# Attention steps signalled by head, with the softmax share between the two heads' peaks

**Trace summary.** How to read it: one execution, slowest core, us unless ns; L and a number is a source line. 1 busy time by engine, 2 the same in 40 slices (tenths; PEclk the granted TensorE clock), 3 DMA queues, 4 the chain that set the end, 5 groups by cost and what they waited for, 6 DMA issues and landing times.

```text
span 4179.8 us, 54686 instructions
## 1 busy us (share of the span) xinstructions
PE 3958.8 (95%) x21234; PEld 2221.1 (53%) x21264; DVE 2237.8 (54%) x4580; ACT 1082.9 (26%) x2250; POOL 66.7 (2%) x124
## 2 busy tenths in 40 slices
PE   6999998889999999999999999979899999999997
PEld 3545554567555555545555455546675555555553
DVE  3256667546355444554542576674463554445446
ACT  2246553334210000000022465524341100000001
POOL 0000000000000000000000000000000000000000
PEclk9999999999999999999999999989999999999998
DMA  6234111323322231120132121122323111101111
GB/s 226 75 129 141 46 57 44 114 90 126 106 76 91 95 118 61 41 86 31 42 119 82 50 78 50 59 80 106 112 74 121 36 41 41 41 31 67 60 36 61
DMA packets 128066, 327.94 MB, mean 78 GB/s; under 512 B 10816, under 2 KB 61696, under 8 KB 121280
## 3 DMA queue, kind: packets, MB, share of 16 engines
q1 hardware_dynamic: 107968, 268.79, 18.5%
q0 software_dynamic: 9792, 35.86, 2.2%
q10 hardware_dynamic: 10048, 19.80, 1.6%
HBM read 261.42 MB, written 54.47 MB: 76 GB/s over the span
## 4 chain that ended last, share of the span: by engine, by line
PE 80%; DVE 11%; DVEq 3%; ACT 2%; issue 2%; ACTq 1%; DMA 0%; SPq 0%
PE PS L1407 36%; PE PS L867 11%; PE PS L1151 5%; PE PS L1430 4%; DVE big L2048 3%; PE PS L852 2%; DVE big L2051 2%; DVE big L2227 2%; PE PS L976 2%; PE PS L1318 2%; PE PS L1500 1%; DVE hT L2051 1%; PE PS L801 1%; PE PS L1338 1%; PE PS L905 1%
## 5 line engine op out<-in xcount | busy, mean ns | idle before, releaser
L867 PE MATMUL PS<-hT,ring 128*128 128x512 f32 (+1 forms) x2304 | 831.9, 505 | 2.7 <-ACTq L1726 2.7
L867 PEld LDWEIGHTS PS<-hT,ring 128*128 128x128 f32 x2304 | 366.5, 193 | 319.2 <-issue 302.8
L1407 PE MATMUL PS<-hT,ring 128*128 128x512 f32 x832 | 367.5, 593 | 5.6 <-issue 5.6
L1407 PE MATMUL PS<-xT 128*128 128x512 f32 x704 | 309.9, 592 | 3.4 <-DVEq L2804 2.7
L1407 PE MATMUL PS<-hT,xT 128*128 128x512 f32 x704 | 310.8, 594 | 0.0
L1407 PEld LDWEIGHTS PS<-hT,ring 128*128 128x128 f32 x832 | 157.1, 190 | 205.1 <-issue 204.9
L1760 ACT ACTIVATE big<-xT,tk 128x896 bf16<-128x896 f32 (+2 forms) x192 | 231.7, 1207 | 55.4 <-DVEq L2244 43.7
L2227 DVE TENSOR_SCALAR_CACHE_REDUCE big<-xT,tk 128x384 bf16<-128x384 f32 (+5 forms) x262 | 215.1, 821 | 25.8 <-issue 0.5
L1151 PE MATMUL PS<-big,ring 128*128 128x512 f32 x512 | 227.0, 592 | 0.0
L1407 PEld LDWEIGHTS PS<-xT 128*128 128x128 f32 x704 | 133.5, 190 | 172.8 <-issue 167.7
L1571 ACT ACTIVATE big<-big 128x1152 f32<-128x1152 f32 x72 | 83.8, 1163 | 543.5 <-DVEq L2987 529.6
(11 more groups left out here) (393 smaller groups left out, 5307.5 us busy)
## 6 DMA issues: line engine op xcount, KB each, us to landing
big<-in_w_ada SPq DMA_DIRECT2D x80, 512.0 KB, 6.1
ring<-in_w_in SPq DMA_DIRECT2D x54, 512.0 KB, 3.6
scr<-big POOLq DMA_DIRECT2D x40, 576.0 KB, 3.1
ring<-in_w_gate SPq DMA_DIRECT2D x44, 512.0 KB, 3.6
ring<-in_w_up SPq DMA_DIRECT2D x44, 512.0 KB, 4.5
ring<-in_w_out SPq DMA_DIRECT2D x32, 512.0 KB, 3.5
hT<-in_kcache SPq DMA_DIRECT2D x16, 1024.0 KB, 6.5
hT<-in_vcache SPq DMA_DIRECT2D x16, 1024.0 KB, 7.0
```

What stands on the lines that cost most here:

```text
L867: x = mm(PS[:, o:o + m], w[:, k, :], hT[:, k, c0:c0 + m], start=(k == 0), stop=(k == KT - 1))
L1407: i = mm(bank(b), w[:, k, :], x[:, k, :], start=(k == 0), stop=(k == n - 1))
```

**Timings so far.**

| what | value |
|---|---|
| time, median of 3 runs | 4181.23 us (4179.35 to 4192.59) |
| profiled execution: its own time, and the span of the profile | 4182.27 us, 4179.8 us |
| TensorE matmul busy | 3958.8 us, 95% of the span |
| VectorE, ScalarE busy | 2237.8 us (54%), 1082.9 us (26%) |
| chain that ended last | TensorE 80%, VectorE 11% |
| attention of layer 1, 750 to 950 us: TensorE, VectorE, ScalarE busy | 175.48, 94.54, 75.20 us of 200 |
| attention of layer 2, 2790 to 2995 us: TensorE, VectorE, ScalarE busy | 178.68, 105.18, 73.86 us of 205 |

**Reference program.**

```python
logits = jnp.einsum('bqhd,bqkhd->bqhk', q, kg).astype(f32) * (ATT_DH ** -0.5)
logits = jnp.where(valid[:, :, None, :], logits, -jnp.inf)
p = jax.nn.softmax(logits, axis=-1).astype(v.dtype)
return jnp.einsum('bqhk,bqkhd->bqhd', p, vg)
```

**Change tried.** The signals of logits, maxima and exponentials count heads instead of steps (a sample step counts two). For masked prompt blocks, TensorE waits for each head's own exponential of the step before, writes that head's mask, and then issues the two products together, each with its own signal. `peak` is split into two calls, one for each head, each with its own reduction and signal; in a unit's second chunk one operation makes the combined negated maximum in place of three. ScalarE waits, exponentiates and signals by head, and makes the rescaling factor of a second chunk from the two negated maxima by head. On VectorE `share` of the unit that has ended now stands between the peak of head 0 and the peak of head 1 of the next step. Where the next step is a sample step, it stays ahead of the peak. The diff, without the changes of counts on other waits:

```diff
@@ -156,9 +156,9 @@
     def __init__(self, sem, per_layer, unit, first):
         self.sem, self.per_layer, self.unit, self.first, self.made = sem, per_layer, unit, first, 0
 
-    def up(self):
-        self.made += 1
-        return self.sem, self.unit
+    def up(self, times=1):
+        self.made += times
+        return self.sem, times * self.unit
 
     def at(self, l, n):
 
@@ -330,8 +330,8 @@
         bis_cnt = signal("bis_cnt", 32 if ACT_FROM < 7 else 0)
         mask_ready = signal("mask_ready", 1)
         kc_in, vc_in = signal("kc_in", 8, 16), signal("vc_in", 8, 16)
-        att_logits, att_max, att_exp, att_diag, att_pt, att_ptc = [
-            signal("att_" + n, NU if n == "diag" else NS) for n in ("logits", "max", "exp", "diag", "pt", "ptc")]
+        att_logits, att_max, att_exp = [signal("att_" + n, 2 * NS) for n in ("logits", "max", "exp")]
+        att_diag, att_pt, att_ptc = [signal("att_" + n, NU if n == "diag" else NS) for n in ("diag", "pt", "ptc")]
         att_o = signal("att_o", 12)
         att_oc = signal("att_oc", 12)
         att_om, att_os = signal("att_om", 4), signal("att_os", 4)
...
@@ -1270,11 +1270,10 @@
 
                     def logits(i):
                         t, hp, c = T_STEPS[i]
-                        if i:
-                            pe.wait_ge(*att_exp.at(l, i))
                         if t == PT0 and hp == 0:
                             pe.wait_ge(*mask_ready.at(l, 1))
                         if t == "s":
+                            pe.wait_ge(*att_exp.at(l, 2 * i))
                             p, both = hp, selb[:, 2 * hp:2 * hp + 2, :]
                             if c == 0:
                                 pe.wait_ge(*kc_in.at(l, 2 * p + 2))
@@ -1285,21 +1284,25 @@
                                     for r in range(2):
                                         key = kc[r][:, x, c0:c0 + m] if c0 < PAST else rot[:, K_ + x, TPR:TOK]
                                         n = mm(PS[HALF[r], z:z + m], qz[:, 2 * p + r, x, :], key, start=False, stop=(x == 1))
-                            n.then_inc(*att_logits.up())
+                            n.then_inc(*att_logits.up(2))
                             return
                         m, c0 = width(i), 512 * c
                         dst = [PS[:, L_AT + 512 * h:L_AT + 512 * h + m] for h in range(2)]
                         if t >= PT0:
                             m0 = 2 * SC_OFF[t - PT0] + c0
                             for h in range(2):
+                                pe.wait_ge(*att_exp.at(l, 2 * i - 1 + h))
                                 mm(dst[h], ident_b, masks[:, m0:m0 + m], start=True, stop=False)
+                        elif i:
+                            pe.wait_ge(*att_exp.at(l, 2 * i))
                         for h in range(2):
                             n = mm(dst[h], rot[HALF[h], Q_ + hp, t * 128:(t + 1) * 128], rot[HALF[h], K_ + hp, c0:c0 + m],
                                    start=(t < PT0), stop=(t >= PT0))
+                            if t >= PT0:
+                                n.then_inc(*att_logits.up())
                         if t < PT0:
                             for h in range(2):
-                                n = mm(dst[h][:, m - 128:m], ident_b, neg_b, start=False, stop=True)
-                        n.then_inc(*att_logits.up())
+                                mm(dst[h][:, m - 128:m], ident_b, neg_b, start=False, stop=True).then_inc(*att_logits.up())
 
                     def turn(i):
                         (t, hp, c), u = T_STEPS[i], T_UNIT[i]
@@ -1901,22 +1904,26 @@
                     def weigh(i):
                         (t, hp, c), u = T_STEPS[i], T_UNIT[i]
                         st, pr = stat[u % 2], prob[u % 2]
-                        sc.wait_ge(*att_max.at(l, i + 1))
                         if c == 0 and u >= 2:
                             sc.wait_ge(*att_pt.at(l, T_END[u - 2] + 1))
                         if t == "s":
                             x, m = (0, 1024) if c == 0 else (1024, 128)
+                            sc.wait_ge(*att_max.at(l, 2 * i + 2))
                             act_(pr[:, x:x + m], PS[:, L_AT:L_AT + m], ACT.Exp, scale=0.125, bias=st[2 + c][:, 0:1],
                                  accum_out=st[4 + c][:, 0:1])
-                        else:
-                            m = min(512, (t + 1) * 128 - 512 * c)
-                            for h in range(2):
-                                x = h * 1024 + c * 512
-                                act_(pr[:, x:x + m], PS[:, L_AT + 512 * h:L_AT + 512 * h + m], ACT.Exp, scale=0.125,
-                                     bias=st[2 + c][:, h:h + 1], accum_out=st[4 + c][:, h:h + 1])
-                        if c == 1:
-                            act_(st[7], st[6], ACT.Exp)
-                        dr().then_inc(*att_exp.up())
+                            if c == 1:
+                                act_(st[7], st[6], ACT.Exp)
+                            dr().then_inc(*att_exp.up(2))
+                            return
+                        m = min(512, (t + 1) * 128 - 512 * c)
+                        for h in range(2):
+                            x = h * 1024 + c * 512
+                            sc.wait_ge(*att_max.at(l, 2 * i + h + 1))
+                            act_(pr[:, x:x + m], PS[:, L_AT + 512 * h:L_AT + 512 * h + m], ACT.Exp, scale=0.125,
+                                 bias=st[2 + c][:, h:h + 1], accum_out=st[4 + c][:, h:h + 1])
+                            if c == 1:
+                                act_(st[7][:, h:h + 1], st[2][:, h:h + 1], ACT.Exp, scale=-1.0, bias=st[3][:, h:h + 1])
+                            dr().then_inc(*att_exp.up())
 
                     def keep(i):
                         t, hp, c = T_STEPS[i]
...
@@ -2650,20 +2657,12 @@
                         V.tensor_copy(qz[o, :, h // 2, h * TS:(h + 1) * TS], smp(rot[o, Q_ + h // 2, :]))
                     dr()
 
-                    def peak(i):
+                    def peak_samples(i):
                         t, hp, c = T_STEPS[i]
                         st = stat[T_UNIT[i] % 2]
-                        dv.wait_ge(*att_logits.at(l, i + 1))
-                        if t == "s":
-                            w, m = 1, 1024 if c == 0 else 128
-                            V.reduce_max(st[c][:, 0:1], PS[:, L_AT:L_AT + m], AX.X)
-                            if c == 0:
-                                V.memset(st[0][:, 1:2], 0.0)
-                            else:
-                                V.memset(st[1][:, 1:2], 0.0)
-                        else:
-                            m = min(512, (t + 1) * 128 - 512 * c)
-                            V.reduce_max(st[c], PS[:, L_AT:L_AT + 1024].rearrange("p (h k) -> p h k", h=2)[:, :, 0:m], AX.X)
+                        dv.wait_ge(*att_logits.at(l, 2 * i + 2))
+                        V.reduce_max(st[c][:, 0:1], PS[:, L_AT:L_AT + (1024 if c == 0 else 128)], AX.X)
+                        V.memset(st[c][:, 1:2], 0.0)
                         dr()
                         if c == 1:
                             tt_(st[1], st[0], st[1], ALU.max)
@@ -2673,13 +2672,26 @@
                         if c == 1:
                             tt_(st[6], st[3], st[2], ALU.subtract)
                             dr()
+                        dr().then_inc(*att_max.up(2))
+
+                    def peak(i, h):
+                        t, hp, c = T_STEPS[i]
+                        st = [x[:, h:h + 1] for x in stat[T_UNIT[i] % 2]]
+                        m = min(512, (t + 1) * 128 - 512 * c)
+                        dv.wait_ge(*att_logits.at(l, 2 * i + h + 1))
+                        V.reduce_max(st[c], PS[:, L_AT + 512 * h:L_AT + 512 * h + m], AX.X)
+                        dr()
+                        if c == 0:
+                            V.tensor_scalar(st[2], st[0], -0.125, None, ALU.mult)
+                        else:
+                            stt(st[3], st[1], -0.125, st[2], ALU.mult, ALU.min)
                         dr().then_inc(*att_max.up())
 
                     def share(u):
                         last = T_END[u]
                         t, hp, c = T_STEPS[last]
                         st, heads = stat[u % 2], 1 if t == "s" else 2
-                        dv.wait_ge(*att_exp.at(l, last + 1))
+                        dv.wait_ge(*att_exp.at(l, 2 * last + 2))
                         if u >= 2:
                             dv.wait_ge(*att_pt.at(l, T_END[u - 2] + 1))
                         total = st[4][:, 0:heads]
@@ -2718,10 +2730,15 @@
                         out = T_TURN.index(i - 2) if i - 2 in T_TURN else None
                         if out is not None and T_OUT[out] > (T_OUT[out - 1] if out else 0):
                             place(out)
+                        samples = i < NS and T_STEPS[i][0] == "s"
+                        if i < NS and not samples:
+                            peak(i, 0)
```

(12 more changed lines are left out.)

**Estimate beforehand.** The prediction took TensorE, about 88% busy in attention and strictly in order, as the bound. About 51 us of added waits less 20 us regained gave about 31 us more: 4212 us, range 4180 to 4238.

**After the run.** Change in run time: +2.2%.

The kernel became slower: 4275.64 us, the median of 4 runs (4263.68 to 4286.66), against 4183.48 us for the kernel before, also 4 runs. The ratio is 1.0217, with a 95% interval from 1.0178 to 1.0255. The profiled execution took 4284.34 us, with a span of 4282.6 us against 4179.8 us.

The account below looks back on a forecast made before the run.

Parts of the forecast that it names:

- the prediction's sum: Whole kernel: 51 us more waiting in attention, less 20 us given back, about 31 us slower.
- The waiting that was added: TensorE ahead of the turn: wait of about 2.3 us, 1.7 us more, 30 times, about 51 us.
- its own parts: Wait ahead of the turn: reduction, scaling and gaps about 0.9 us, less 0.3; share 1.2 us (one chunk) or 1.8 (two).
- the 0.3 us taken off: Wait ahead of the turn: some 0.3 us less because head 0's product ends before head 1's.
- The 20 us that would come back: Attention stretches: earlier head 0 exponentials, masks by head, fewer small VectorE operations, work moved into longer stalls; 20 us regained.
- The prediction's strongest case for the other side: Attention: exponential-to-exponential round sets the pace; 48 prompt steps 0.4 us shorter each, 4161 us; chance of over 0.3% faster 0.12.

**Why the direction was right and the size a third of the measured one.**

The prediction said slower, 4212 us with a range from 4180 to 4238; the measured time was 4275.64 us, 92 us above the kernel before, where the prediction's sum was 31.

The main cause, stated outright: VectorE's share, the call that makes the diagonal matrices that TensorE's turn needs, was put behind head 0's peak, which needs the next step's products. TensorE waits 79.0 us for the diagonals where it waited 24.4, and its granted clock in attention falls from 0.93 to 0.81 and 0.84 (layers 1 and 2; 1.00 is 2.4 GHz). With share put back ahead of both peaks and everything else of the change kept, the kernel took 4185.27 us, within 0.2% of the kernel before. With share moved behind the peak in the kernel before, and nothing else, it took 4292.87 us.

- **The waiting that was added was right in total, in part by luck.** The prediction had share no longer overlapping the products, a wait of about 2.3 us and so 1.7 us more at each of 30 places (15 in a layer, where a prompt step follows the end of a unit), 51 us. Measured: 54.6 us more, 1.8 us a place. But its own parts, 1.8 us behind a unit of one chunk and 2.4 us behind one of two, give a mean of 2.1 us over the 7 and 8 such places of a layer. In layer 1 these waits measured 1.9 and 2.9 us in the mean, so the rounding up to 2.3 hid parts that were too small. One such part is the 0.3 us taken off because head 0's product would end first: at a pair of steps of the first layer head 0's reduction starts at 834.77 us, 0.03 us after the end of both products at 834.74, as the trace models it. The first product's own signal released nobody early there.
- **The 20 us that would come back did not.** The prediction gave them back for earlier exponentials of head 0, masks by head and fewer small operations in second chunks; in all, VectorE has more instructions, 339 for 306 in the attention of layer 1. TensorE's idle time in attention grew by 54.8 us and the waits for the diagonals by 54.6, so nothing was regained elsewhere. Nor is there a gain without the waits: the kernel with share ahead of both peaks, which has all three, came to a ratio of 1.0010 (1.0001 to 1.0020), and TensorE idled 49.1 us in attention where it had idled 48.9. The prediction's strongest case for the other side, 20 us faster because the attention's round and not TensorE's order sets the pace, fails by the same run.
- **The step that failed most is that the sum had only idle time in it.** "The sum is about 31 us" priced matmuls at their old durations and put the clock at nothing. TensorE's busy time in the attention of the two layers grew by 43.9 us for the same matmuls, at the lower clock. That this follows from the waits is shown by the run in which 12 added matmuls went into each of the 30 waits: the clock returned to 0.92 and 0.94, TensorE's own work fell back to about 349 us of busy time (348.4 before the change, 392.4 with it), and the kernel took 4246.45 us in place of 4275.64.

So in the profiled execution, which took 4284.34 us, the sum is 54.8 us idle, 43.9 us of slower matmuls, and 4.1 us outside attention. The part of the clock differs from run to run: the four runs had a mean granted clock from 0.970 (4263.68 us) down to 0.963 (4286.66 us). An estimate for the median is 33 us, which is 92 less the idle time and the 4 us outside, both taken as in the profiled execution.

At one pair of steps in the first layer, the turn behind a wait of 3.36 us took 3.79 us for the 16 matmuls that took 2.05 before the change, and the granted clock from its start on was 0.50, the lower level of 1.2 GHz. The Trainium skill describes such a fall, in "TensorE: Matmul & The Clock Gate", section "HAM oscillation — how this bites in real kernels": waits for a DMA between groups of matmuls let the array's clock fall to half, and the next group starts at that level. The trace agrees at this place, with a wait for VectorE, but not behind every wait: of two turns behind waits of 2.62 us one took 2.05 us and one 3.52. What decides between them stays open.

**What to carry to other kernels.**

Before moving an operation on an engine that works in order, ask what each of its neighbours waits for: an operation whose inputs are ready must not stand behind one that waits for the very engine that needs its result. When a change adds waits on TensorE, allow for slower matmuls behind them as well. Here these cost 0.8 us for each microsecond of added waiting in the profiled execution, an estimated 0.6 at the median run, and 0.6 (40.0 for 68.8 us) with share behind the whole peak in the kernel before. And before signalling in finer pieces, ask whether anything waits for the engine that is released earlier: here TensorE's idle time was 48.9 us without the finer signals and 49.1 us with them.

**What the hardware showed that was not expected.**

The prediction had nothing for the loss to the clock. From 838 to 847 us of the changed kernel TensorE was busy 8.90 of 9.00 us and was granted 0.50, after it had idled 3.36 us. Over the attention of both layers the lower level cost 0.8 us of slower matmuls for each microsecond of added waiting (43.9 and 54.8 us) in the profiled execution.

A kernel with more matmuls can be faster; this was expected only once the lower clock had been seen. With 12 added in each of the 30 waits the granted clock was 0.92 and 0.94 in place of 0.81 and 0.84, and the kernel took 4246.45 us in place of 4275.64. Not every place was mended: behind the wait that had been 3.36 us, here 0.84 us of added matmuls and 2.58 us idle, the turn still took 3.68 us.
